# Recurrence gates one tile later, a lagging third tile, and compression with stationary blocks in a two-block fp32 network

**Profile.** One profiled execution on the slowest core, in us unless ns is written; L12 is line 12 of the kernel. 1 busy time (PEld: TensorE's weight loads), 2 busy tenths in 40 slices (PEclk: granted clock), 3 DMA queues, 4 the chain that ended last, 5 costly groups with the idle time before them and its releaser, 6 DMA issues.

```text
span 2481.1 us, 29748 instructions
## 1 busy us (share of the span) xinstructions
PE 2323.6 (94%) x11044; PEld 1833.3 (74%) x11044; DVE 1445.4 (58%) x1987; ACT 1162.0 (47%) x1469; POOL 544.6 (22%) x230
## 2 busy tenths in 40 slices
PE   6999999999999999689999999999957899999998
PEld 5866777788778667377887778777745588777786
DVE  5277674611352675777887888888855580245342
ACT  3244342222332444376766777677734552334333
POOL 3111324434422112200000000000012344323242
PEclk9999999999989999889999999999978999999999
DMA  7211238823342111399999999999952233322231
GB/s 218 53 43 43 72 100 249 249 78 99 104 121 72 51 43 52 122 340 351 358 362 360 356 358 364 366 366 366 346 187 64 76 88 100 94 68 69 61 98 63
DMA packets 381092, 436.00 MB, mean 176 GB/s; under 512 B 12944, under 2 KB 287808, under 8 KB 380992
## 3 DMA queue, kind: packets, MB, share of 16 engines
q1 hardware_dynamic: 359268, 402.31, 48.5%
q10 hardware_dynamic: 19420, 23.95, 3.2%
q0 software_dynamic: 2304, 8.39, 0.8%
HBM read 410.50 MB, written 22.02 MB: 174 GB/s over the span
## 4 chain that ended last, share of the span: by engine, by line
PE 56%; issue 32%; DVE 6%; DMA 3%; ACT 2%; POOL 1%; ACTq 0%; DVEq 0%; SPq 0%; POOLq 0%
PE bank L810 20%; PE bank L814 10%; PE bank L1052 5%; PE bank L1314 5%; DMA mod_raw<-in_w_mod_dram 2%; PE bank L940 2%; PE bank L1027 2%; PE bank L1088 2%; PE bank L1069 2%; PE bank L837 2%; PE bank L841 1%; PE bank L829 1%; DVE mod_sum L2056 1%; ACT head L1444 1%; PE bank L1353 1%
## 5 line engine op out<-in xcount | busy, mean ns | idle before, releaser
L751 POOL TENSOR_TENSOR rest<-raw,head 128x1024 fp32r<-128x1024 f32 (+1 forms) x210 | 524.3, 2501 | 1091.5 <-ACT head L1444 1091.4
L2323 DVE TENSOR_TENSOR rest_m<-raw_m,head_m 128x2048 fp32r<-128x2048 f32 (+2 forms) x270 | 567.5, 2112 | 132.9 <-ACT head_m L1505 132.1
L1505 ACT ACTIVATE head_m<-raw_m 128x2048 fp32r<-128x2048 f32 (+2 forms) x270 | 477.1, 1774 | 203.8 <-DMA raw_m<-in_moe_wu_dram 71.8
L1444 ACT ACTIVATE head<-raw 128x1024 fp32r<-128x1024 f32 (+1 forms) x210 | 225.2, 1076 | 250.4 <-PE bank L814 197.2
L810 PE MATMUL bank<-HH,head 128*128 128x512 f32 x760 | 307.2, 404 | 15.7 <-ACT head L1444 15.7
L810 PE MATMUL bank<-HL,head 128*128 128x512 f32 x760 | 301.8, 397 | 0.0
L1184 PE MATMUL bank<-head_m,XH 128*128 128x512 f32 (+1 forms) x720 | 280.8, 390 | 8.3 <-DVE rest_m L2323 6.2
L1184 PE MATMUL bank<-rest_m,XH 128*128 128x512 f32 (+1 forms) x720 | 271.7, 377 | 0.0
L1184 PE MATMUL bank<-head_m,XL 128*128 128x512 f32 (+1 forms) x720 | 271.5, 377 | 0.0
L814 PE MATMUL bank<-HH,rest 128*128 128x512 f32 x760 | 192.6, 395 | 0.0
L810 PEld LDWEIGHTS bank<-HH,head 128*128 128x128 f32 x760 | 144.5, 190 | 58.7 <-ACT head L1444 17.7
(11 more groups left out here) (406 smaller groups left out, 3843.8 us busy)
## 6 DMA issues: line engine op xcount, KB each, us to landing
raw_m<-in_moe_wd_dram SPq DMA_DIRECT2D x75, 1024.0 KB, 8.4
raw_m<-in_moe_wg_dram SPq DMA_DIRECT2D x60, 1024.0 KB, 6.8
raw_m<-in_moe_wu_dram SPq DMA_DIRECT2D x60, 1024.0 KB, 8.0
raw<-in_w_in_dram SPq DMA_DIRECT2D x110, 512.0 KB, 4.0
raw_m<-in_moe_wg_dram SPq DMA_DIRECT2D x30, 768.0 KB, 6.1
raw_m<-in_moe_wu_dram SPq DMA_DIRECT2D x30, 768.0 KB, 5.1
raw<-in_w_o_dram SPq DMA_DIRECT2D x24, 512.0 KB, 3.9
mod_raw<-in_w_mod_dram ACTq DMA_DIRECT2D x12, 1024.0 KB, 6.6
```

The costliest lines, as they stand in the source:

```text
L751: pool.tensor_tensor(rest[slot][:, 0:kt, :], raw[slot][:, 0:kt, :], head[slot][:, 0:kt, :], ALU.subtract).then_inc(weights_split, 1)
L1444: act.activation(head[slot][:, 0:kt, :], raw[slot][:, 0:kt, :], ACT.Copy).then_inc(head_done, 1)
L1505: act.activation(head_m[slot][:, 0:width], raw_m[slot][:, 0:width], ACT.Copy).then_inc(gran_head, 1)
L2323: dve.tensor_tensor(rest_m[slot][:, 0:width], raw_m[slot][:, 0:width], head_m[slot][:, 0:width], ALU.subtract).then_inc(gran_split, 1)
```

**Starting point.**

| | before |
|---|---|
| median of three runs | 2484.21 us (2478.0 to 2484.8) |
| profiled execution's own time | 2482.89 us |
| its span | 2481.1 us |
| TensorE matmul busy | 2323.6 us, 94% |
| VectorE busy | 1445.4 us, 58% |
| ScalarE busy | 1162.0 us, 47% |
| GpSimd busy | 544.6 us, 22% |
| mean granted TensorE clock | 0.97 |

**Reference program.**

```python
def compress(k, pos, w1, b1, w2, b2):          # once for keys, once for values, per layer
    n_cmp = s // 16 - 1                        # 31 overlapping windows of 32 tokens
    win = ... (win + pos).reshape(bsz, g, n_cmp, 32 * 64)
    return jax.nn.gelu(win @ w1 + b1) @ w2 + b2      # hidden width 256

z = h @ w_in                                   # mixer projections
# second block
proj = h @ w_in
x_rnn, z_rnn, q, k, v, z_attn, g_r, g_a = jnp.split(proj, IN_SPLITS, axis=-1)
xc = causal_depthwise_conv(x_rnn, conv_w[l], conv_b[l])          # four taps
# rg_lru, 8 blocks of 128 channels
r = sigmoid(einsum("bshi,hij->bshj", xh, w_a) + b_a)
i = sigmoid(einsum("bshi,hij->bshj", xh, w_x) + b_x)
a = exp(-8 * r * softplus(-lam)); bx = sqrt(1 - a * a) * i * xf
h[t] = a[t] * h[t-1] + bx[t]
y_rnn = (h * silu(z_rnn)) @ w_out_rnn[l]
```

**Patch.** Four things are done. (1) `together` runs two tiles side by side as before and the third two chunks behind them, so that it ends last; the head of tile 3 in a mixer is copied ahead of the key copies. (2) In the second block ScalarE takes convolution inputs two tiles ahead of the sigmoids instead of one, and the gate matmuls of chunk k stand behind tile k + 3 for all k, so three Z tiles now lie among them. (3) In the compression the 65 token blocks (two groups of 32 and the position column) are stationary and the 256 columns of `W1` move; VectorE copies the result, and small matmuls against a 0/1 matrix turn it round and add the position term. (4) The gelus read that result and come behind the sigmoid of the gates; the bias sum on VectorE goes.

```diff
-            def together(n0, hi, lo, ready_hi, ready_lo, order=range(KT), count=3):
-                pe.wait_ge(head_done, n0 + count)
+            def together(n0, hi, lo, ready_hi, ready_lo, order=range(KT), third=True):
+                pe.wait_ge(head_done, n0 + 2)
...
+                def behind(j):
+                    n, k = n0 + 2, order[j]
+                    slot = n % RING
+                    if j == 0:
+                        pe.wait_ge(weights_split, n + 1)
+                        if n >= RING:
+                            pe.wait_ge(bank_free[slot], n // RING)
+                    for w, x in ((head, hi), (head, lo), (rest, hi)):
+                        last = pe.matmul(bank[slot][:, :], w[slot][:, k, :], x[:, k, :],
+                                         start=(j == 0 and w is head and x is hi), stop=(j == KT - 1 and w is rest))
+                    if j == KT - 1:
+                        last.then_inc(tile_done, 1)
...
                     if j >= 1:
                         low(j - 1)
+                    if third and j >= 2:
+                        behind(j - 2)
                 low(KT - 1)
+                if third:
+                    behind(KT - 2)
+                    behind(KT - 1)
...
                 for kv in range(2):
+                    for tp in range(CMP_PAIRS):
+                        last = pe.matmul(bank[3 + kv][0:65, 0:256],
+                                         A2[:, kv, :, :].rearrange("p g n -> p (g n)")[:, tp:tp + 8 * 64 + 1:8],
+                                         W1[:, kv, tp, :], start=(tp == 0), stop=(tp == CMP_PAIRS - 1))
+                    last.then_inc(hid_done, 1)
+                tile(n0 + M_GATES, HH, HL)
+                for kv in range(2):
+                    pe.wait_ge(hid_taken, 2 * l + kv + 1)
                     for m in range(2):
-                        b = bank[3 + 2 * kv + m]
-                        for tp in range(CMP_PAIRS):
-                            last = pe.matmul(b[:, 0:3 * NCMP].rearrange("p (g n) -> p g n", g=3),
-                                             W1[:, kv, tp, m * P:(m + 1) * P],
-                                             A2[:, kv, :, tp:tp + 8 * (NCMP - 1) + 1:8],
-                                             start=(tp == 0), stop=(tp == CMP_PAIRS - 1))
-                        last.then_inc(hid_done, 1)
-                tiles(n0 + M_GATES, 2, HH, HL)
+                        pe.matmul(bank[5 + kv][:, m * 64:m * 64 + 2 * NCMP], hid[:, kv, m * P:(m + 1) * P],
+                                  pick[0:65, :], start=True, stop=True).then_inc(hid_done, 1)
+                tile(n0 + M_GATES + 1, HH, HL)
...
             together(B2_X, HH, HL, *normed(3 * KT))
-            for k in range(3, KT):
-                tile(B2_X + k, HH, HL)
-                lru_gates(k - 3)
-            lru_gates(KT - 3)
-            lru_gates(KT - 2)
-            tile(B2_Z, HH, HL)
-            lru_gates(KT - 1)
-            for n in range(B2_Z + 1, B2_RNN):
+            for k in range(KT):
+                tile(B2_X + 3 + k, HH, HL)
+                lru_gates(k)
+            for n in range(B2_Z + 3, B2_RNN):
                 tile(n, HH, HL)
...
-                    if kind > 0:
+                    if kind > 1:
                         heads_ahead(n, 1)
                     act.wait_ge(tile_done, n + 1)
+                    if kind == 0:
+                        make_head(n0 + 3)
...
             conv_in(0)
+            conv_in(1)
             for k in range(KT):
-                if k + 1 < KT:
-                    conv_in(k + 1)
-                if k >= KT - 2:
+                if k + 2 < KT:
+                    conv_in(k + 2)
+                else:
                     make_head(B2_Z + k - KT + 4)
...
-                for j in range(4):
-                    dve.wait_ge(hid_done, 4 * l + j + 1)
-                    dve.tensor_tensor(bsum[:, j:j + 1], bank[3 + j][:, 2 * NCMP:2 * NCMP + 1],
-                                      col("cmp_b1", 4 * l + j), ALU.add).then_inc(bsum_ready, 1)
+                for g in range(GROUPS):
+                    step(dve.tensor_scalar(pick[:, g * NCMP:(g + 1) * NCMP], cst[:, K_ID + 32 * g:K_ID + 32 * g + NCMP],
+                                           cst[:, K_ID + 64:K_ID + 65], None, ALU.add))
+                for kv in range(2):
+                    dve.wait_ge(hid_done, 6 * l + kv + 1)
+                    dve.tensor_copy(hid[:, kv, :], bank[3 + kv][0:65, 0:256]).then_inc(hid_taken, 1)
```

More of the change, by code:

```diff
@@ L306, in build @@
                 b2row = sb("b2row", [NCMP, HD], stack=s2)
-                bsum = sb("bsum", [P, 4], stack=s2)
+                hid = sb("hid", [65, 2, 256], stack=s2)
+                pick = sb("pick", [P, 2 * NCMP], stack=s2)
                 HG = sb("HG", [P, 2, 2, GROUPS * NCMP], stack=s2)
@@ L482, in build @@
         hid_done = sem("hidden_done")
-        bsum_ready = sem("bsum_ready")
+        hid_taken = sem("hidden_taken")
         gelu_ready = sem("gelu_ready")
@@ L816, in tile @@
                 last.then_inc(tile_done, 1)
-            def together(n0, hi, lo, ready_hi, ready_lo, order=range(KT), count=3):
-                pe.wait_ge(head_done, n0 + count)
-                for n in range(n0, n0 + count):
+            def together(n0, hi, lo, ready_hi, ready_lo, order=range(KT), third=True):
+                pe.wait_ge(head_done, n0 + 2)
+                for n in range(n0, n0 + 2):
                     if n >= RING:
@@ L832, in low @@
                             last.then_inc(tile_done, 1)
+                def behind(j):
[10 more added lines that the diff above has]
+                        last.then_inc(tile_done, 1)
                 for j, k in enumerate(order):
                     ready_hi(k)
-                    for n in range(n0, n0 + count):
+                    for n in range(n0, n0 + 2):
                         pe.matmul(bank[n % RING][:, :], head[n % RING][:, k, :], hi[:, k, :], start=(j == 0), stop=False)
                     if j == 0:
-                        pe.wait_ge(weights_split, n0 + count)
-                    for n in range(n0, n0 + count):
+                        pe.wait_ge(weights_split, n0 + 2)
+                    for n in range(n0, n0 + 2):
                         pe.matmul(bank[n % RING][:, :], rest[n % RING][:, k, :], hi[:, k, :], start=False, stop=False)
@@ L930, in mixer @@
                     pe.wait_ge(hl_ready, first)
-                together(n0, HH, HL, *normed(KT * 2 * l), count=first)
+                together(n0, HH, HL, *normed(KT * 2 * l), third=(l == 1))
                 tiles(n0 + first, M_GATES - first, HH, HL)
@@ L988, in mixer @@
                 L, n1 = 2 * l + 1, n0 + N_PROJ
-                together(n1, MH, ML, head_in, rest_in, order=[4, 5, 6, 0, 1, 2, 7, 3], count=2)
+                together(n1, MH, ML, head_in, rest_in, order=[4, 5, 6, 0, 1, 2, 7, 3], third=False)
                 tile(n1 + 2, MH, ML)
@@ L1385, in _ @@
             together(B2_O, GH, GL, lambda k: pe.wait_ge(u2h_ready, 2 * KT + k + 1),
-                     lambda k: pe.wait_ge(u2l_ready, 2 * KT + k + 1), count=2)
+                     lambda k: pe.wait_ge(u2l_ready, 2 * KT + k + 1), third=False)
             for k in range(1, KT):
@@ L1654, in _ @@
                 heads_ahead(n0 + M_Q, 5)
[L1656 to L1661, removed]
                 n = n0 + M_GATES
@@ L1664, in _ @@
                 take(act.activation(GT[:, :], bank[n % RING][0:3 * HEADS, :], ACT.Sigmoid), n)
+                for kv in range(2):
+                    act.wait_ge(hid_done, 6 * l + 2 * kv + 4)
+                    for m in range(2):
+                        act.activation(HG[:, kv, m, :], bank[5 + kv][:, m * 64:m * 64 + 2 * NCMP], ACT.Gelu_apprx_tanh,
+                                       bias=col("cmp_b1", 4 * l + 2 * kv + m)).then_inc(gelu_ready, 1)
                 keys(2)
```

**Outcome.** The edit saved 0.97% of the run time.

| | before | after |
|---|---|---|
| median | 2484.21 us | 2455.82 us (2452.72 to 2461.3, five runs) |
| ratio of the two | | 0.9903, 95% interval 0.9882 to 0.9924 |
| span of the profiled execution | 2481.1 us | 2454.0 us |
| TensorE matmul busy | 2323.6 us | 2309.5 us |

The ratio is worth 19 to 29 us. In nineteen later runs the kernel before had a median of 2481.22 us.

What follows compares the result with a forecast made beforehand. TensorE was taken to bound both the recurrence input and the second mixer; -10 us (recurrence input, net), -4 (second mixer) and -14 (compression) sum to -28 us: 2456 us, range 2448 to 2467, with 0.95 for faster by over 0.3%.

Steps and rivals of the forecast that it cites:

- The compression: Compression in each layer: 64 records of 0.215 us plus 1 us of small matmuls replace 21.8 us; -7 us twice, -14 us.
- The feared case: Compression: strided stationary blocks load twice as slowly, 6 us more per layer, and Z bank waits eat the gain: 2492 us; slower 0.02.
- The pauses of the recurrence inputs: Recurrence input, tile 3 to last gates: 65.8 us against 47.4 at full clock; 18.4 us of pauses and lower clock go.
- The wait at the bank of Z tile 0: Recurrence input, Z tile 3: ScalarE frees the reused bank late in its decay loop; 8 us new wait, 1 us clock.
- The further 1 us at a later bank: Recurrence input, after Z tile 3: another 1 us of new wait charged at a later bank.
- The side-by-side tiles of the second mixer: Second mixer, before tile 3: lagging third tile and earlier head copy remove waiting, some 1 us of pause remains; -4 us.
- The start of the recurrence inputs: Recurrence input, first tiles: the lagging third tile gives 1.3 us.

**Why the prediction was right, and where its reasons missed.**

The forecast was -28 us and 2456 us; the measured median is 2455.82 us, against 2484.21 before. The main cause has two parts. First, the compression: with the token blocks as stationary operand its matmuls take 13.8 us and the small second step 0.8 us where 21.8 us stood, -7.1 us in each of two layers, and with this part alone the kernel took 2470.7 us (ratio 0.9953 to the kernel before, 7 to 17 us). Second, ScalarE working two tiles ahead in the recurrence inputs: with this alone the kernel took 2465.9 us (0.9933), and the stretch from tile 3 (the first behind the three side-by-side tiles) to the first output tile of the recurrence fell from 149.8 to 138.9 us, of which 1.5 us are a higher clock that no run explains.

- **The compression, forecast -14 us: right.** It was costed from a row of another matmul: four records of an f32 gate matmul took 1.72 us for 512 columns each, so 256 columns are 0.215 us, and 64 records 13.8. The trace has 13.81. Before, the weight loads set the pace: they were busy for 43.6 us, the whole of the two compressions, while 93 columns at the gate matmul's rate would be an estimated 0.08 us a record against the 0.17 measured. The Trainium skill (TensorE: Matmul & The Clock Gate, LDWEIGHTS) says that a weight load takes a time in proportion to its columns, columns / 1.2 ns; by it the load of 65 columns would be about half that of 128. Here the record went only from 208 to 198 ns, so the measurement decides; it costs nothing, as the matmuls of 0.216 us are the longer of the two. The feared case, strided blocks that load in twice the time (0.42 us a record), did not come.
- **The pauses of the recurrence inputs, forecast as 18.4 us removed: right in size, the reason only in part.** Eight tiles with their gates ran in 58.8 us, without a pause. The prediction put all 18.4 us down to the head copy that stands behind the sigmoids of the gates just computed. That holds for four cycles of tile and gates, which went from 9.3 to 7.3 us when ScalarE's order alone was changed: 8 us. Another 8.5 us were at two pairs of gates in a row, where no tile waited for a head: 6.26 us until VectorE had finished the convolution that the second pair reads, and 2.2 of low clock behind it. ScalarE's new order alone left a wait of 4.83 us there; the later gates removed it. The last 1.8 us were a low clock at tile 3, whose pause stands behind no sigmoid; with the lagging third tile alone that pause fell from 1.84 to 0.67 us and the 16 matmuls behind it from 5.53 to 3.99.
- **The wait at the bank of Z tile 0, forecast 8 us and 1 us of clock: right in place, near in size.** It was 7.2 us, and 1.5 us of low clock. The further 1 us at a later bank did not come. But that bank alone is not what costs. With the first three Z tiles copied out before the decay loop, waits of 2.3 and 3.0 us with a low clock after each took its place, the first behind the last sigmoid, a head copy and the copy of Z tile 0, the second behind the decay loop, the square roots and a table load, and the stretch took 140.5 instead of 140.3 us. It is ScalarE's whole chain behind the last gates that Z tiles wait for. Whether copies ahead of the last sigmoids, where ScalarE is idle for 4.8 us, would shorten it was not tried. In that chain each table load took 1.28 us in the trace, which agrees with the Trainium skill (ScalarE: Activation LUTs, What ACT_TABLE_LOAD costs), about 1283 ns; the drain of about 1380 ns that it adds doesn't show here as idle time, since the load at 1941.25 began 0.01 us after the sigmoid and the exponential 0.02 us after the load.
- **What the prediction did not separate: which of the two reorderings pays.** It added up what is removed and what is given back without asking which edit does which. Putting the last gates later on TensorE removes a wait of 4.8 us at two pairs of gates in a row and makes ScalarE's decay loop begin 3.7 us later, counted from tile 3 (59.5 instead of 55.8 us), with no plain tile left to cover it. With the whole change but these gates in their old places, the stretch took 139.1 us and the kernel 2449.5 us (ratio 0.9873); with only these gates moved it took 154.2 us for 149.8, and 2484.9 us in all (1.0011). This piece of the change brings no gain that a run shows, and within the whole change the stretch is 1.3 us longer with it (140.34 against 139.07, one execution each).
- **The side-by-side tiles of the second mixer, forecast -4 us: the step that missed most.** The third tile lags so that tile 3 has its head and bank in time, and the step said that some 1 us of pause remains. That pause is there, 0.8 us, but a new one of 2.4 us stands two tiles later: VectorE empties the third side-by-side tile only behind copies that wait for a transfer, and before it had done so only some 0.2 us ahead of the tile that needs the bank. The mixer gained 1.7 us. With the lagging tile and the earlier head copy alone the kernel had the same two pauses and took 2477.9 us (0.9982).
- **The start of the recurrence inputs, forecast -1.3 us: a term mis-sized, 0.2 us.** The prediction counted what the lagging tile leaves to do at the end (1.4 us), and not what is missing at the beginning: ScalarE delivers a chunk every 2.25 us, two tiles use one up in 1.4 us and three in 2.1, and TensorE, with the third tile held back, waits for the next. All three tiles were done 19.9 us after the first matmul, where it was 18.9, and of the pause behind them 1.2 us went; 0.2 us were left.

With these misses the touched stages sum to 25.5 us in the traces, in place of 28. That the median lay so close is in part luck. The earlier median of the kernel before was 3 us above the one of its nineteen later runs. In the recurrence inputs a sum came out right whose parts had other causes than those given. And the experts' stage, which the change doesn't touch, was 6.5 us shorter in the one trace and other stages longer.

**What to carry to other kernels.**

When an engine that feeds TensorE does several jobs in a fixed order, ask which of them stands in front of the copy that the next tile waits for; moving only that order, with no change on TensorE, gave some 9 us here. Before moving dependent work later on TensorE, look at how long the chain behind it is and how many independent tiles are left to cover it. For many small f32 matmuls try both operands as the stationary one: here 64 records of 256 columns took 13.8 us and 128 of 93 took 21.8.

**What the runs showed of the hardware that was not expected.**

The granted clock after equal pauses differs from trace to trace. Ahead of tile 3 of the recurrence inputs TensorE was idle for 1.83 us in the kernel with only the gates moved, and the next 16 matmuls, from the first one's start to the start of the 17th, took 5.37 us at a granted clock of 0.68. With 1.84 us of idle time in the kernel whose only change was ScalarE two tiles ahead they took 3.83 us at 1.00, that is 2.4 GHz; without a pause they take 3.73. So a term for the clock after such a pause was 0.1 us here or 1.6.

The clock also fell while TensorE was busy. In the second mixer 64 small matmuls and the next 16 of a tile took 7.6 us before at a granted clock of 1.00, but 10.7 us at 0.68 in the kernel with only the new compression. The same two groups in the first mixer took 7.6 us before, and 10.7 us at 0.68 in the kernel with only ScalarE's new order, which differs from the one before nowhere up to there. So the new compression is not needed for it. In the second mixer of the whole change they took 9.2 us, some 1.5 of the 2.4 us by which its stretch behind the compression is longer. What sets it stays open.

The experts' stage, whose instructions the change doesn't touch, took 763 to 777 us. These are the two rows of that stage, before and after, in the table of stretches (stretch, us, busy time of TensorE, its weight loads, VectorE, ScalarE and GpSimd, granted clock, DMA share, GB/s):

```profile
1054.25:1827.14 772.89, 741.99 (x3435) 609.81 (x3435) 622.17 (x389) 543.23 (x424) 0.01 (x2) 0.99 0.97 352
```

```profile
1044.94:1811.32 766.38, 738.76 (x3435) 611.35 (x3435) 621.68 (x389) 544.47 (x424) 0.01 (x2) 0.99 0.98 355
```

The mean clock is the same there, and the DMA engines are busy 97 and 98% of the time at 352 and 355 GB/s. Over eight traces, one of each kernel, the four with the lagging third tile had 763.4 to 767.5 us here and the four without it 771.2 to 776.7. Whether this is chance, or comes from something that the lagging tile moves, was not tried and stays open; it might explain why the kernel with everything but the gates' places measured 31 us faster (26 to 37) where its touched stages account for 27.
